# Up-projection of a gated ConvFFN: seven block products per tile pair in place of eight

## The diff under test

Tiles 0 to 3 stay as they were. For the other 18, the product of the 2 x 2 blocks of weights (rows: the `ua` and the `ub` columns; columns: the two halves of the depth) with the 2 x 2 blocks of tokens is made by seven products of 4 depth blocks and 274 tokens, in the form of Winograd: four sums of weights and four of tokens go in, and sums of the products come out. That is 7 x 4 x 3 = 84 matmuls for a pair.

- The token sums are made once, during tiles 1 to 3.
- The weights of a pair come in four loads of 128 x 512 in place of one of 128 x 2048. VectorE makes four sums, ScalarE seven high parts and VectorE seven low parts, of 512 columns each.
- VectorE adds the products into the four blocks; ScalarE does the first tap and copies the first product.
- The gate's norm factor is no longer multiplied into the hidden tile; each down output is multiplied by it instead.
- The hidden tiles' high and low parts are made in the last step and after it, no longer along the way.

TensorE's order within a step and what each product waits for:

```diff
+            if j == A11:
+                out, first, x_hi, x_lo = ab[:, 0, 0:FHALF], True, xnH[:, 0:KH, lower], xnL[:, 0:KH, lower]
...
+            elif j == S2:
+                out, first, x_hi, x_lo = ab[:, 1, 0:FHALF], True, t2_high, t2_low
...
+            elif j == A12:
+                out, first, x_hi, x_lo = ab[:, 0, 0:FHALF], False, xnH[:, KH:KM, lower], xnL[:, KH:KM, lower]
+                pe.wait_ge(S["counted_or_copied"], TOOK + 2 * m + 1)
+            elif j == S3:
+                out, first, x_hi, x_lo = ab[:, 1, 0:FHALF], False, t3_high, t3_low
+                pe.wait_ge(*took(m, "u2"))
+            elif j == S1:
+                out, first, x_hi, x_lo = c, True, xnH[:, 0:KH, upper], xnL[:, 0:KH, upper]
...
+            elif j == A22:
+                out, first, x_hi, x_lo = ab[:, 1, 0:FHALF], False, t4_high, t4_low
+                pe.wait_ge(*took(m, "u3"))
+            else:
+                out, first, x_hi, x_lo = c, False, xnH[:, KH:KM, upper], xnL[:, KH:KM, upper]
+                pe.wait_ge(*took(m, "c22"))
+            pe.wait_ge(S["score_or_low"], product_of(m, j))
+            w_hi, w_lo = pieceH[j], piece(pieceL, m, j)
+            for k in range(KH):
+                pe.matmul(out, w_hi[:, k, :], x_hi[:, k, :], start=first and k == 0, stop=False, skip_group_check=True)
+                pe.matmul(out, w_hi[:, k, :], x_lo[:, k, :], start=False, stop=False, skip_group_check=True)
+                last = pe.matmul(out, w_lo[:, k, :], x_hi[:, k, :], start=False, stop=k == KH - 1, skip_group_check=True)
+            last.then_inc(S["value_or_piece_used"], 1)
+
+        for m in range(STEPS):
+            for j in range(7):
+                product(m, j)
```

VectorE's list of a step, in its order, and the operations it calls (one sum, one low part and one take stand for their like):

```diff
+        def first_sum(m):
+
+            dve.wait_ge(*arrived(m, A22, 2))
+            step(dve.tensor_tensor(piece(pieceR, m, S1)[:, :, :], piece(pieceR, m, S3)[:, :, :], piece(pieceR, m, A22)[:, :, :], ALU.add), S["count_or_sum"], free=True)
...
+        def low_piece(m, j):
+
+            dve.wait_ge(S["relu_or_high"], product_of(m, j))
+            step(dve.tensor_tensor(piece(pieceL, m, j)[:, :, :], piece(pieceR, m, j)[:, :, :], pieceH[j][:, :, :].bitcast(F32), ALU.subtract), S["score_or_low"], free=True)
...
+        def take_u3(m):
+
+            dve.wait_ge(S["value_or_piece_used"], product_of(m, S3))
+            step(dve.tensor_tensor(u3[:, :], bank_of(m)[:, 1, 0:FHALF], p1_copy[m % 2][:, :], ALU.add), S["compare_or_take"], free=True)
...
+        def taps(m):
+
+            x, w = aext[(FS + m) % 2], ffn_col[:, FS + m, :]
+            dve.wait_ge(S["counted_or_copied"], TOOK + 2 * m + 2)
+            step(dve.scalar_tensor_tensor(yext[:, :], x[:, 1:1 + OUT_W], w[:, 1:2], yext[:, :], ALU.mult, ALU.add))
+            step(dve.scalar_tensor_tensor(yext[:, :], x[:, 2:2 + OUT_W], w[:, 2:3], yext[:, :], ALU.mult, ALU.add), S["ua_conv"], free=True)
...
+        for m in range(STEPS):
+            more = m + 1 < STEPS
+            if m:
+                take_c12(m - 1)
+            low_piece(m, S4)
...
+            if more:
+                first_sum(m + 1)
+                second_sum(m + 1)
+                fourth_sum(m + 1)
+                third_sum(m + 1)
+                low_piece(m + 1, A11)
+            take_u2(m)
+            if m:
+                taps(m - 1)
+            if more:
+                low_piece(m + 1, S2)
+            take_c11(m)
...
+            take_u3(m)
+            if more:
+                low_piece(m + 1, A12)
+            if m:
+                gate_pieces(m - 1)
...
+            take_c22(m)
+            if more:
+                low_piece(m + 1, S3)
+                low_piece(m + 1, S1)
...
+            take_c21(m)
+            if more:
+                low_piece(m + 1, A22)
```

The down output:

```diff
-            step(dve.tensor_tensor(halved(x2T[:, n, :]), src[:, :, 0:FHALF], halved(x2T[:, n, :]), ALU.add), free)
+            step(dve.tensor_tensor(halved(scaled[:, :]), src[:, :, 0:FHALF], halved(rt560[:, :]), ALU.mult), free)
+            step(dve.tensor_tensor(x2T[:, n, :], scaled[:, :], x2T[:, n, :], ALU.add), S["x2_sum"])
```

More of the change, by code:

```diff
@@ L41 @@
 NF = D_FF // P
+KH = KM // 2
+A11, S2, A12, S3, S1, A22, S4 = range(7)
+EXT_BYTES = 2272
+WIDE_HALF = 1120
+EARLY_COLS = 12 * P
 KEEP_PROMPT = min(TOP_K, NPR // 4)
@@ L226, in build_in @@
     relb = fixed("relb", [N_BUCKETS + 1, N_HEADS])
+    SMALL_END = fixed.at
     def C(name, n=P):
@@ L370, in build_in @@
     xres = nc.alloc_sbuf_tensor_at("xres", [P, NT, D_MODEL], F32, offset=q.at)
-    assert q.at + NT * D_MODEL * 4 <= q.end
-    tile = T * 4
+    assert q.at + NT * D_MODEL * 4 <= SEL_END
+    tile, wide = T * 4, FT * 4 + 16
     fstn = nc.alloc_sbuf_tensor_at("fstn", [32, D_FF // 2], F32, offset=XN + 4 * tile)
-    spots = [WR + tile * i for i in range(32768 // tile)] + [SGB + tile * i for i in range(KM)]
-    spots += [q.at + tile * i for i in range((q.end - q.at) // tile)]
-    spots += [M1 - tile * (i + 1) for i in range(2)]
@@ L377, in build_in @@
-    EARLY_HI = len(spots) - NF
-    late = [XN + tile * i for i in range(KM)] + [TAILS + tile * i for i in range(NF - EARLY_HI - KM)]
+    late_rows = nc.alloc_sbuf_tensor_at("late_rows", [18, D_FF - EARLY_COLS], F32, offset=q.at)
+    early_rows = nc.alloc_sbuf_tensor_at("early_rows", [18, EARLY_COLS], F32, offset=XN + 5 * wide)
+    bval = q("bval", [P, FT])
+    x4 = [q.at]
+    q.at += KH * FHALF * 4
+    spots = [WR + tile * i for i in range(14)] + [q.at + tile * i for i in range(7)] + [NEG_AT]
@@ L379, in build_in @@
+    assert q.at + 7 * tile <= SEL_END
+    t1_plain = nc.alloc_sbuf_tensor_at("t1_plain", [P, KH, FHALF], F32, offset=spots[14])
+    ytmp = [nc.alloc_sbuf_tensor_at(f"ytmp{i}", [P, FT], F32, offset=spots[16 + i]) for i in range(4)]
+    high_at = [SGB + wide * i for i in range(8)] + [TAILS + KM * FT * 4 + wide * i for i in range(2)] + [TAILS + wide * i for i in range(7)] + [XN + wide * i for i in range(5)]
     hf = [nc.alloc_sbuf_tensor_at(f"hf{i}", [P, FT], F32, offset=spots[i]) for i in range(NF)]
@@ new lines, in build_in @@
+    pieceR, pieceL, pieceH = [], [], []
+    order = (A11, A12, A22, S2, S3, S4)
+    for m in range(3):
+        per = []
+        for j in range(7):
+            if j == S1:
+                at = LONG + 16384 * ((FS, FS + 1, FS + 2)[m] % 3) + 2048 * (6, 7, 6)[m]
+            elif m < 2:
+                at = LONG + 16384 * ((FS, FS + 2)[m] % 3) + 2048 * order.index(j)
+            else:
+                at = None
+            per.append(at)
+        pieceR.append([at and nc.alloc_sbuf_tensor_at(f"piece{m}_{j}", [P, KH, P], F32, offset=at) for j, at in enumerate(per)])
+        pieceL.append([at and nc.alloc_sbuf_tensor_at(f"pieceL{m}_{j}", [P, KH, P], F32R, offset=at) for j, at in enumerate(per)])
@@ new lines, in build_in @@
+    pieceH = [nc.alloc_sbuf_tensor_at(f"pieceH{j}", [P, KH, P], F32R, offset=LONG + 16384 * ((FS + 1) % 3) + 2048 * j) for j in range(7)]
+    p1_copy = [nc.alloc_sbuf_tensor_at(f"p1_copy{i}", [P, FHALF], F32, offset=SQ_AT + WIDE_HALF * i) for i in range(2)]
+    assert SQ_AT + WIDE_HALF + FHALF * 4 <= 16512 + 4 * PACK["spread"][1]
+    u2 = nc.alloc_sbuf_tensor_at("u2", [P, FHALF], F32, offset=16512 + 4 * PACK["tri"][0])
+    assert PACK["tri"][0] * 4 + FHALF * 4 <= 4 * PACK["place"][1] and PACK["place"][1] <= PACK["unplaced"][0]
@@ L451, in build_in @@
     products += [(k, n) for k in ("yb", "wo") for n in range(KM)]
-    products += [(k, f) for f in range(NF) for k in ("ua", "ub")]
+    products += [(k, f) for f in range(FS) for k in ("ua", "ub")]
     products += [("dn", n) for n in range(KM)]
@@ L624, in build_in, with arrived, took, tokens_at @@
     Q_FILL = 4
+    STEPS = NF - FS
+    def arrived(m, j, parts):
+        if j in (A11, A12):
+            return s_row_then_piece[2 + m % 2], 16 + 32 * (m // 2) + 16 * parts
+        return s_query_then_piece[m % 2], 16 * len(range(m % 2, NS, 3)) + 32 * (m // 2) + 16 * parts
+    SUMS, TOOK = COMPARE + 1, 2 * len(COUNTED_STEPS)
+    TAKEN = ("u2", "c11", "u3", "c22", "c21", "c12", "a_full")
+    def took(m, what):
+        return S["compare_or_take"], 2 * len(COUNTED_STEPS) + len(TAKEN) * m + TAKEN.index(what) + 1
+    TOKEN_ORDER = [("plain", 0), ("high", 0), ("plain", 1), ("plain", 2), ("high", 1), ("high", 2), ("plain", 3), ("high", 3), ("high", 4)]
+    def tokens_at(what, p):
+        what = {"made": "plain", "split": "high"}.get(what, what)
+        return 2 * KM + TOKEN_ORDER.index((what, p)) + 1
+    def bank_of(m):
+        return G[(turn[("dn", 0)] + STEPS - m) % 2]
+    def bank_c(m):
+        return TB[:, m % 2, 0:FHALF]
     def nat_buf(r):
@@ L1345, in _ @@
                 last.then_inc(S["fst_ready"], 1)
-        for f in range(NF):
-            pe.wait_ge(S["w_split"], WO_PARTS + f + 1)
+        for f in range(FS):
+            pe.wait_ge(S["w_split"], split_turn(f))
             for kind, c in (("ua", 0), ("ub", P)):
@@ L1387, in turn_last @@
             last.then_inc(S["y_trans"], 1)
```

(177 more changed lines are left out.)

260 lines of the change are left out of this document (210 added, 50 removed).

## What the kernel has to compute

```python
xn2 = rms_norm(x, g_ffn)
up = xn2 @ w_up                               # (tokens, 1024) @ (1024, 2 * 2816)
a_up, b_up = up[..., :D_FF], up[..., D_FF:]
a_ext = jnp.concatenate([ffn_past, a_up], axis=1)
a_c = causal_dwconv(a_ext, fcw, fcb)          # depthwise, width 3
x = x + (jax.nn.silu(a_c) * b_up) @ w_down
# also returned: the last two rows of a_ext of each sequence
```

## Where the time went without the edit

| | us |
|---|---|
| median of 3 runs | 1184.63 |
| lowest, highest run | 1181.61, 1184.64 |
| profiled execution, first to last instruction | 1218.6 |
| TensorE matmuls busy in it | 1112.9 (91%) |
| VectorE busy in it | 773.0 (63%) |
| ScalarE busy in it | 311.0 (26%) |

### Its profile

How to read it: one execution, slowest core, us unless ns; L and a number is a source line. 1 busy time by engine, 2 the same in 40 slices (tenths; PEclk the granted TensorE clock), 3 DMA queues, 4 the chain that set the end, 5 groups by cost and what they waited for, 6 DMA issues and landing times.

```text
span 1218.6 us, 16828 instructions
## 1 busy us (share of the span) xinstructions
PE 1112.9 (91%) x6738; PEld 896.5 (74%) x6738; DVE 773.0 (63%) x1576; ACT 311.0 (26%) x634; POOL 176.6 (14%) x187
## 2 busy tenths in 40 slices
PE   5999999998889999966677799999999999999996
PEld 3658897763667743435345479999999999999996
DVE  5297997788879899888451154486666665552211
ACT  2111233122101234422122232432323222232220
POOL 0012110000011223156653400000000000001011
PEclk9999999999889999976667899999999999999999
DMA  9110640105044445256747433123232323133331
GB/s 309 46 69 6 216 149 1 69 1 176 32 171 129 150 163 173 81 160 209 224 143 234 121 80 104 35 70 99 76 98 76 98 77 98 55 88 98 90 106 35
DMA packets 109607, 134.49 MB, mean 110 GB/s; under 512 B 8081, under 2 KB 76588, under 8 KB 108484
## 3 DMA queue, kind: packets, MB, share of 16 engines
q1 hardware_dynamic: 90997, 76.67, 20.8%
q0 software_dynamic: 13184, 45.42, 12.0%
q10 hardware_dynamic: 5349, 11.34, 2.7%
HBM read 127.89 MB, written 5.51 MB: 109 GB/s over the span
## 4 chain that ended last, share of the span: by engine, by line
PE 75%; DVE 13%; issue 5%; ACT 4%; another core or an unknown queue 2%; DMA 1%; ACTq 0%; DVEq 0%
PE G L1307 12%; PE G L1308 12%; PE G L1309 12%; PE G L1017 8%; PE G L782 6%; PE G L802 6%; PE TB L1145 2%; ACT late L2291 2%; PE G L954 2%; DVE junk L1626 2%; PE UB L1242 2%; DVE ksel L1842 1%; PE UB L1133 1%; PE G L1112 1%
## 5 line engine op out<-in xcount | busy, mean ns | idle before, releaser
L1307 PE MATMUL G<-xnH,whi 128*128 128x274 f32 x704 | 205.2, 291 | 1.1 <-DVE aext L1998 0.7
L1308 PE MATMUL G<-xnL,whi 128*128 128x274 f32 x704 | 203.5, 289 | 0.0
L1309 PE MATMUL G<-xnH,wlo 128*128 128x274 f32 x704 | 202.9, 288 | 0.0
L1017 PE MATMUL G<-xnT,wring 128*128 128x280 f32 x512 | 142.3, 433 | 9.2 <-ACT sgb L2087 3.7
L1307 PEld LDWEIGHTS G<-xnH,whi 128*128 128x128 f32 x704 | 132.4, 188 | 1.8 <-issue 0.9
L1308 PEld LDWEIGHTS G<-xnL,whi 128*128 128x128 f32 x704 | 133.4, 189 | 0.0
L1309 PEld LDWEIGHTS G<-xnH,wlo 128*128 128x128 f32 x704 | 133.1, 189 | 0.0
L1017 PEld LDWEIGHTS G<-xnT,wring 128*128 128x128 f32 x512 | 101.1, 204 | 40.8 <-issue 7.8
L1929 DVE TENSOR_TENSOR wlo<-wraw,whi 128x2048 fp32r<-128x2048 f32 (+1 forms) x38 | 76.4, 2011 | 86.2 <-ACT whi L2462 85.5
L2602 POOL DMA_INDIRECT ksel<-in_cache_k_dram,gather_row x64 | 69.1, 1080 | 336.9 <-DVE gather_row L1794 176.0
L1307 PE MATMUL G<-hfH,whi 128*128 128x274 f32 x352 | 102.6, 292 | 0.0
(11 more groups left out here) (423 smaller groups left out, 2111.6 us busy)
## 6 DMA issues: line engine op xcount, KB each, us to landing
wraw<-in_w_up_dram SPq DMA_DIRECT2D x44, 512.0 KB, 5.1
wring<-in_w_in_dram SPq DMA_DIRECT2D x8, 2048.0 KB
wraw<-in_w_down_dram SPq DMA_DIRECT2D x16, 704.0 KB, 4.5
qB<-scr_q SPq DMA_DIRECT2D x32, 256.0 KB
wring<-in_w_in_dram ACTq DMA_DIRECT2D x3, 2048.0 KB
wring<-in_w_o_dram SPq DMA_DIRECT2D x2, 2048.0 KB
toep<-scr_toep SPq DMA_DIRECT2D x1, 2432.0 KB, 15.1
wqi<-in_w_in_dram SPq DMA_DIRECT2D x2, 1024.0 KB, 9.6
```

The source lines that it names most:

```text
L1017: last = pe.matmul(out[:, i, 0:b - a], w[:, j, c:c + P], x[:, j, a:b], start=(j == 0), stop=(j == depth - 1))
L1307: pe.matmul(out, w_hi, x_hi, start=start, stop=False)
L1308: pe.matmul(out, w_hi, x_lo, start=False, stop=False)
L1309: return pe.matmul(out, w_lo, x_hi, start=False, stop=stop)
```

## Timing with the edit

Change in run time: +0.72%.

| | before | changed |
|---|---|---|
| median of 12 runs, us | 1181.65 | 1188.93 |
| lowest to highest, us | 1178.74 to 1186.62 | 1186.81 to 1197.06 |
| ratio, 95% interval | | 1.0072 [1.0055, 1.0089] |
| profiled execution: span, us | 1218.6 | 1187.1 |

The changed kernel is slower by 0.72%. That ratio is not the quotient of the two medians, which lie 7.3 us apart; the means of the 12 runs lie 8.1 us apart. The spans cannot be subtracted: the profiled execution of the kernel before came to the branch output projection 40 us later (708.5 against 668.2 us), out of stages that the change does not touch. So both traces are read from the first matmul of the up-projection to the end: 421.8 us before, 429.9 us after, 8.1 us more, as the means of the runs have it.

What follows compares the result with a forecast made beforehand. The prediction took VectorE to bound each pair at 13.2 us against the old 12.1: +20 us over 18 pairs, plus about 4 for the start, 3 for waits and 2 for the end, +29 us; 1213 us, range 1192 to 1240.

Steps and rivals of the forecast that it cites:

- the term that was to carry the loss: 18 up-projection pairs, each going from TensorE's 12.1 us to VectorE's 13.2 us: +20 us.
- A step costs VectorE 13.2 us, and waits add about 3 us over all: Up-projection pair: VectorE's operations together 13.2 us, above TensorE's 10.6, +20 us over 18 pairs; waits inside the step +3.
- TensorE's saving of 27 us will not show, since VectorE binds: Up-projection: 84 matmuls for 96 would alone gain 18 x 1.5 = 27 us, but VectorE's 13.2 us binds the pair.
- The start costs about 4 us, the end about 2: Token sums and first step's fill: about +4 us; second operation on down outputs and hidden low parts left for end: +2.
- The strongest way to the other side: VectorE's 512-column operations overlap some 0.15 us each: step about 11.5 us, kernel some 1178 us; chance of over 0.3% faster 0.09.

## Afterwards

### Why the direction came out right and the size did not

The forecast was 1213 us, 28 to 29 us slower, with 1192 as the lower bound; measured was 1188.93 against 1181.65 us, a ratio of 1.0072. The main cause: a step now goes at the pace of VectorE's list, 11.93 us, hardly under the old pair's 12.19, and a fixed cost of about 12.5 us around the first and last step is more than the 4.5 us that 18 such steps gain. VectorE, not TensorE, sets the pace: TensorE's 84 matmuls at 0.127 us would be 10.7 us, while VectorE was busy 166 of 170 us and waited for no other engine from 850 to 1000 us. So of the 27 us of matmuls that were taken away 4.5 us came back, and the fixed cost (gap ahead of the first step 5.5, first and last step 5.2, down-projection and tail 2.4, less 0.6 in tiles 0 to 3) made the sum 8.1 us.

That VectorE binds was right. That the kernel came out slower was in part luck: the term that was to carry the loss had the wrong sign, and a fixed cost twice the forecast one made up for it. With the 6 us that were forecast for start and end, the measured steps would have left the two kernels within 2 us.

- *A step costs VectorE 13.2 us, and waits add about 3 us over all:* this is the step that failed. The single durations were nearly right (684, 804, 445 ns measured for 690, 800, 433; the gate 722 for 790), but adding them up was wrong. An instruction that does not need the one before starts about 85 ns ahead of its recorded end, so 22 instructions whose durations sum to 13.1 us pass in 11.93. With each made to wait for the one before, the step took 14.1 us and the kernel 1226.27 us. The term was forecast as +20 and +3 us and was -4.5.
- *TensorE's saving of 27 us will not show, since VectorE binds:* right but for those 4.5 us. With three quarters of the seven low parts left out in every step after the first, 7 us were gained; with 0.2 us of waiting added to VectorE's list in every step, the steps grew from 11.93 to 12.14 us.
- *The start costs about 4 us, the end about 2:* the start was too small by half, the end was right, and the last step had no term. The gap and the slow first step cost some 8 us, the last step some 2, and the down-projection with its tail 2.4. TensorE stood still 5.5 us while VectorE finished the last token sums (0.9 us of that was a wait for ScalarE's copy), made the first step's four sums and its first low part; then the step waited for u2, the first sum of products, for which TensorE's fourth product waits and which VectorE made only behind the other low parts and the next step's four sums. In the last step a take stood in VectorE's list behind a low part of the down weights, and that behind their load. With 12 instead of 18 steps the loss did not shrink (ratio 1.0085 against 1.0072), so it does not lie in the steps. With low parts left out ahead of the first step alone, the kernel took 1186.18 us, ratio 1.0041, so some two fifths of the loss were VectorE's work at the start; the rest of the fixed cost was read from the trace and not tried.
- *The strongest way to the other side, that the fixed part of 0.15 us overlaps, the step falls to 11.5 us and the kernel to 1178:* the mechanism was the real one, at 0.085 us. Even with the step at 11.4 us, as the run with shorter low parts had it, the kernel was level with the one before (ratio 1.0009), because the fixed cost was undersized there too.

What stays open: with the low parts shortened, the trace shows a second limit under VectorE's, a ring of 11.4 us (weight buffer freed, piece landed, four sums, u2, three products), of which that run's own added wait is some 0.2 us. Whether moving the sums behind u2 would take the step to TensorE's 10.7 us was not tried.

### What to carry to other kernels

Price an engine's queue by the distance from start to start of independent instructions in the profile, not by the sum of their durations; here the difference was 1.2 us in 13.1, 21 us over 18 steps, and decided between about 2.4% and 0.7% slower. When arithmetic is traded from one engine to another, compare the step's bound before and after on both, and give the passage into and out of the new steady state a line of its own in the sum: a saving of 0.25 us a step needs 50 steps to pay 12.5 us. An idle engine is no free help: with the sums moved to GpSimd the kernel was 3.2% slower than the one before in place of 0.7%.

### What the runs showed of the hardware

VectorE overlaps neighbours: 512 columns of two SBUF operands are recorded as 0.69 us but start every 0.60 us when independent, every 0.72 us when the next waits for the result, and 0.72 to 0.79 us when each waits. The Trainium skill's page "Vector Engine (DVE) Microarchitecture Reference", section "Measured stream behaviour on trn2", gives 1.0417 ns a column and about 75 ns an instruction in a queue; for 512 columns that is an estimate of 0.608 us, and the trace agrees. The Trainium skill's page "VectorE: DVE Perf Modes", section "The DRAIN you can't avoid", says that chaining operations without semaphores saves nothing, and also that a next operation that is not held starts earlier. The runs bear out the second and differ from the first (11.93 us a step with waits only where data needs them, 14.1 with a wait after each), and the measurement decides.

GpSimd's sums slowed VectorE operations beside them that read two operands from SBUF: the two taps took 1.42 and 1.72 us instead of 0.80, while the take of u2, with one operand in PSUM, kept its 0.45 us. This is as the Trainium skill's page "SBUF — State Buffer", section "Who interferes with whom", has it: a VectorE instruction with two SBUF inputs contends with a GpSimd instruction that reads SBUF, one with at most one such input does not.

After 5.5 us of standing still TensorE's granted clock was 0.51 from 814 to 820 us, the 1.2 GHz level, and its matmuls started every 0.23 us instead of 0.127; from 820 us on it was back at 1.00.
